# A two-block transformer kernel on one core: smaller first input pieces, dummy products on a zeroed tile, and a new order of the index products, query products and index scores

**Profiler page.** The page is one execution under the profiler, slowest core; times in us unless marked ns, Lnnn a source line. Parts: engine busy times, 40 slices in busy tenths (PEclk is TensorE's granted clock), DMA queues, the critical chain, the costliest instruction groups (busy, mean ns, idle before and its releaser), DMA issues.

```text
span 2469.4 us, 31870 instructions
## 1 busy us (share of the span) xinstructions
PE 2432.3 (98%) x12368; PEld 1988.7 (81%) x12368; DVE 1116.9 (45%) x2116; ACT 1030.1 (42%) x1544; POOL 1258.2 (51%) x1662
## 2 busy tenths in 40 slices
PE   8999999999999999999999999999999999999998
PEld 6777878888777787888888888877977788888887
DVE  6865765222795586422332113198266423211102
ACT  5344576333524477532443323332366533322321
POOL 5533544555553554455555554585443455555553
PEclk9999999999999999999999999999999999999999
DMA  4232212222222212122322222332222222222222
GB/s 154 91 104 76 74 65 72 94 95 101 91 89 73 86 57 79 70 102 94 111 94 94 100 97 86 137 111 69 86 78 69 69 96 101 90 98 94 99 97 85
DMA packets 64689, 224.30 MB, mean 91 GB/s; under 512 B 7399, under 2 KB 10983, under 8 KB 64412
## 3 DMA queue, kind: packets, MB, share of 16 engines
q1 hardware_dynamic: 62908, 216.49, 25.4%
q0 software_dynamic: 1632, 5.78, 0.7%
HBM read 219.57 MB, written 3.99 MB: 91 GB/s over the span
## 4 chain that ended last, share of the span: by engine, by line
PE 87%; DVE 7%; ACT 4%; issue 1%; DMA 0%; SPq 0%; DVEq 0%; ACTq 0%
PE proj L186 76%; PE att L186 1%; PE proj L871 1%; DVE h_low L537 1%; PE att L895 1%; PE att L850 1%; DVE hT L543 1%; PE att L906 1%; PE att L861 1%; PE att L2141 1%; PE att L965 1%; ACT b_logits L2503 1%; ACT weight_high L133 0%; ACT probs L1107 0%; PE att L951 0%
## 5 line engine op out<-in xcount | busy, mean ns | idle before, releaser
L163 POOL TENSOR_TENSOR weight_low<-ring,weight_high 128x256 fp32r<-128x256 f32 x1584 | 1230.3, 808 | 1151.4 <-ACT weight_high L133 1128.0
L186 PE MATMUL proj<-h_high,weight_high 128*128 128x512 f32 x2000 | 787.5, 394 | 7.6 <-ACT raw L1006 3.8
L186 PE MATMUL proj<-h_high,weight_low 128*128 128x512 f32 x2000 | 778.8, 389 | 0.0
L186 PE MATMUL proj<-h_low,weight_high 128*128 128x512 f32 x2000 | 778.8, 389 | 0.0
L133 ACT ACTIVATE weight_high<-ring 128x1024 fp32r<-128x1024 f32 x391 | 411.8, 1054 | 407.5 <-PE proj L186 379.4
L186 PEld LDWEIGHTS proj<-h_high,weight_high 128*128 128x128 f32 x2000 | 375.4, 188 | 102.7 <-ACT sq_ L1006 5.3
L186 PEld LDWEIGHTS proj<-h_low,weight_high 128*128 128x128 f32 x2000 | 375.4, 188 | 78.8
L186 PEld LDWEIGHTS proj<-h_high,weight_low 128*128 128x128 f32 x2000 | 375.6, 188 | 75.3
L2739 DVE TENSOR_TENSOR b_big<-proj,b_big 128x512 f32<-128x512 f32 x42 | 29.0, 691 | 376.3 <-PE proj L186 376.3
L186 PE MATMUL proj<-b_act_high,weight_high 128*128 128x512 f32 (+1 forms) x352 | 134.9, 383 | 0.0
L186 PE MATMUL proj<-b_act_high,weight_low 128*128 128x512 f32 (+1 forms) x352 | 134.6, 382 | 0.0
(11 more groups left out here) (504 smaller groups left out, 3542.6 us busy)
## 6 DMA issues: line engine op xcount, KB each, us to landing
ring<-in_stream SPq DMA_DIRECT2D x396, 512.0 KB, 3.2
xT<-in_x SPq DMA_DIRECT2D x4, 512.0 KB, 7.0
idx<-gate_rows POOLq DMA_DIRECT2D x8, 256.0 KB, 4.3
out<-hT SPq DMA_DIRECT2D x8, 256.0 KB, 2.2
bias_rows<-bias_row SPq DMA_DIRECT2D x2, 512.0 KB
b_logits<-in_mem POOLq DMA_DIRECT2D x1, 1024.0 KB, 7.1
bias_rows<-bias_row SPq DMA_DIRECT2D x1, 768.0 KB
consts<-in_const SPq DMA_DIRECT2D x1, 576.0 KB, 10.4
```

Of the source, the lines that this page charges most:

```text
L163: self.s_low.on(pool.tensor_tensor(self.low[:, c % self.slots, cols], self.raw[:, c % self.slots, cols], self.high[:, c % HIGH, cols], ALU ...
L186: mm = pe.matmul(out, a, b, start=(k == 0 and i == 0), stop=(k == n - 1 and i == 2))
```

**Old kernel.**

| what | value |
|---|---|
| median of 3 runs | 2470.19 us (2466.86 to 2471.57) |
| the profiled execution, its own time | 2471.23 us |
| its span in the trace | 2469.4 us |
| PE busy | 2432.3 us (98%) |
| PE weight loads busy | 1988.7 us (81%) |
| DVE busy | 1116.9 us (45%) |
| ACT busy | 1030.1 us (42%) |
| POOL busy | 1258.2 us (51%) |
| granted TensorE clock, mean | 0.997 of full speed |
| chain that ended last | PE 87%, DVE 7%, ACT 4%, issue 1% |

**Computes.**

```python
h = rms_norm(x, norm_w)
p = h @ w_in                                   # (512, 1024) @ (1024, all columns)
(dsa_q, dsa_ckv, dsa_krope, idx_q, idx_k, idx_w, dsa_z, ...) = jnp.split(p, splits, axis=-1)
...
c_kv = rms_norm(c_kv, kv_norm_w)
iq, ik, k_rope, q_rope = partial_rope(...)     # each of the four
score = jnp.einsum('bth,bths->bts', iwb,
                   jax.nn.relu(jnp.einsum('bthd,bsd->bths', iqb, ik)))
score = jnp.where(causal[None], score, -jnp.inf)
_, sel = lax.top_k(score, topk)                # topk = 128 keys of each query
...
logits = jnp.einsum('bthf,btkf->bthk', qb, kv_sel)
p = jax.nn.softmax(logits, axis=-1)
...
branches = jnp.stack([y_a * jax.nn.silu(dsa_z), y_b * jax.nn.silu(sb_z),
                      y_c * jax.nn.silu(ml_z)], axis=2)
...
return x + (mixed @ w_out).astype(x.dtype)
```

**Patch.** It does these things. The input comes in five pieces (1, 1, 2, 2 and 2 tiles) where it came in four of 2, and the first weight chunk in two halves, each rounded on its own. VectorE zeroes the first tile of `h_high`, and TensorE multiplies it by itself 13 times ahead of the first layer's products. The fourth index product, `idx3`, becomes a lead product of both layers, scaled on VectorE. In the first layer TensorE takes up the sum of squares in the third lead product in place of the second, and ScalarE rounds the second weight chunk ahead of the squares. The products `q1`, `q2`, `q3` come ahead of the first eight index scores and `za0` ahead of the last four; ScalarE's emptying, its ReLUs and its gate logarithms follow in a new order, in which the logarithms stand ahead of `za0`. The rows of the gates are taken in the search's fourth round where it was the sixth, and the turned key in the sixth where it was the fifth.

```diff
 RAW, HIGH = 4, 3
 PIECES = 4
-X_PARTS = 4
+X_PARTS = [(0, 1), (1, 2), (2, 4), (4, 6), (6, 8)]
 HALF = 256
...
         self.n_high += 1
-    def round_first(self, act):
-
-        act.wait_ge(self.s_load[0].sem, 16)
-        for i in range(PIECES):
+    def load_first(self, sp, half, src):
+        cols = slice(half * UNIT // 2, (half + 1) * UNIT // 2)
+        signal = (self.s_first_half, self.s_load[0])[half]
+        signal.on(sp.dma_start(self.raw[:, 0, cols], src[:, cols]), 16)
+
+    def round_first(self, act, half):
+
+        act.wait_ge((self.s_first_half, self.s_load[0])[half].sem, 16)
+        for i in range(half * PIECES // 2, (half + 1) * PIECES // 2):
             cols = slice(i * UNIT // PIECES, (i + 1) * UNIT // PIECES)
             self.s_high.on(act.activation(self.high[:, 0, cols], self.raw[:, 0, cols], ACT.Copy))
...
     toep = lambda i: [(f"toep{i}", "a")] if l == 0 else []
-    g = [("idx0", OWN), ("ms", "a"), ("idx1", OWN)] if l == 0 else [("ms", "a"), ("idx0", OWN), ("idx1", OWN)]
-    g += [("idx2", OWN), ("idx3", "a"), ("q0", "a"), ("iwt", "a"), ("q1", "a"), ("cms", "a"), ("q2", "a")]
-    g += toep(0) + [("q3", "a")] + toep(1)
-    g += [(f"za{i}", "a") for i in range(4)]
+    lead = [(f"idx{i}", OWN) for i in range(4)]
+    g = lead[0:2] + [("ms", "a")] + lead[2:4] if l == 0 else [("ms", "a")] + lead
+    g += [("q0", "a"), ("q1", "a"), ("iwt", "a"), ("q2", "a"), ("cms", "a"), ("q3", "a"), ("za0", "a")]
+    g += toep(0) + [("za1", "a")] + toep(1) + [("za2", "a"), ("za3", "a")]
     g += [(f"zb{i}", "a") for i in range(4)] + [("at", "a")]
     for i in range(4):
...
     tile_of.update({f"b.{n}": f"b.{t}" for n, t in block_tile_of().items()})
     S.G = Groups(groups, S.proj, s_done, {"a": s_a, "v": s_v})
-    S.W = Weights(tiles, S.G, tile_of, RAW, ring, high, low, s_load, s_used, s_high, s_low)
+    S.W = Weights(tiles, S.G, tile_of, RAW, ring, high, low, sem("s_first_half"), s_load, s_used, s_high, s_low)
     return S
...
 NORMS = ["0", "1", "ffn1", "mix", "ffn2", "fin2"]
 SPLIT_NORMS = NORMS[:5]
+WARM_UP = 13
...
     high, low, _ = lead
-    total, spread = ((1, 3), (1, 5)) if n == NORMS[0] else ((0, KD - 2), (1, 0))
+    total, spread = ((2, 3), (2, 5)) if n == NORMS[0] else ((0, KD - 2), (1, 0))
     def ready(k):
...
 def norm_root(S, act, n, name):
-    S.W.round(act, name)
+    S.W.round(act, "idx1" if n == NORMS[0] else name)
     bank = S.G.whole(act, name)
     act.wait_ge(S.s_h.sem, KD * NORMS.index(n))
...
         high, _, weights = lead_of(0)
         for k in range(KD):
-            act.wait_ge(S.s_x[k * X_PARTS // KD].sem, 16)
+            for i, (a, _) in enumerate(X_PARTS):
+                if a == k:
+                    act.wait_ge(S.s_x[i].sem, 16)
             S.s_lh.on(act.activation(high[:, k, :], xT[:, k, :], ACT.Copy, scale=weights[:, k:k + 1]))
-            if k == 1:
-                W.round_first(act)
+            if k in (0, 2):
+                W.round_first(act, k // 2)
+        W.round_one(act)
         for k in range(KD):
             S.s_sq.on(act.activation(square_place(S, NORMS[0], k), xT[:, k, :], ACT.Square))
-            if k == 1:
+            if k == 3:
                 W.round_one(act)
-        act.wait_ge(S.s_set.sem, 3)
+        act.wait_ge(S.s_set.sem, 4)
     def spread(sp, step):
...
         begin(l)
+        def warm_up(pe):
+
+            pe.wait_ge(S.s_set.sem, 1)
+            for _ in range(WARM_UP):
+                pe.matmul(att[3][:, :], S.h_high[:, 0, 0:P], S.h_high[:, 0, :], start=True, stop=True)
+
         def dense(name, ready=None):
             out = G.open(pe, name)
-            if name == "idx3":
+            if name == "q0":
                 ready = lambda k: pe.wait_ge(S.s_hl.sem, KD * l + k + 1)
             W.product(pe, name, out[:, :], h_parts, ready=ready)
...
                                   start=True, stop=True))
-        lead_product(S, pe, NORMS[l], "idx0", 0, lead_of(l), "ms")
-        lead_product(S, pe, NORMS[l], "idx1", 1, lead_of(l), "ms")
-        lead_product(S, pe, NORMS[l], "idx2", 2, lead_of(l), "ms")
-        dense("idx3")
+        if l == 0:
+            warm_up(pe)
+        for i in range(4):
+            lead_product(S, pe, NORMS[l], f"idx{i}", i, lead_of(l), "ms")
         dense("q0")
+        dense("q1")
         out = G.open(pe, "iwt")
-        pe.wait_ge(s_led.sem, s_led.base + 4)
+        pe.wait_ge(s_led.sem, s_led.base + 5)
         for b in range(TB):
             tr = pe.transpose(out[:, b * SMALL:(b + 1) * SMALL], misc[GATE:GATE + SMALL, b * P:(b + 1) * P],
                               ident[GATE:GATE + SMALL, GATE:GATE + SMALL])
         G.close(tr)
-        dense("q1")
+        dense("q2")
         out = G.open(pe, "cms")
         pe.wait_ge(s_csq.sem, s_csq.base + 1)
         G.close(pe.matmul(out[:, :], ones, csq, start=True, stop=True))
+        dense("q3")
         pe.wait_ge(s_ridx.sem, s_ridx.base + 3)
         index_scores(SC[0:8])
-        dense("q2")
+        dense("za0")
         if l == 0:
             toeplitz(pe, 0)
         pe.wait_ge(s_relu.sem, s_relu.base + 4)
         index_scores(SC[8:12])
-        dense("q3")
+        dense("za1")
         if l == 0:
             toeplitz(pe, 1)
-        for i in range(4):
-            dense(f"za{i}")
+        dense("za2")
+        dense("za3")
         for i in range(4):
             dense(f"zb{i}")
...
         norm_copy(S, act, NORMS[l])
-        act.wait_ge(s_led.sem, s_led.base + 4)
+        move("q0", dq[:, 0, :], scale=HD ** -0.5)
+        act.wait_ge(s_led.sem, s_led.base + 5)
         s_ir.on(act.activation(g_i, misc[GATE:GATE + ML_H, :], ACT.Identity, bias=vecs[GATE:GATE + ML_H, 45:46]))
-        move("idx3", idx[:, 3, :])
-        settle(act, s_a)
         s_csq.on(act.activation(csq, ckv, ACT.Square))
-        move("q0", dq[:, 0, :], scale=HD ** -0.5)
+        move("q1", dq[:, 1, :], scale=HD ** -0.5)
         W.round(act, "iwt")
         bank = G.whole(act, "iwt")[:, 0:TB * SMALL].rearrange("p (a b) -> p a b", b=SMALL)
         G.empty(act.activation(iwt[:], bank[:, :, SMALL - IDX_H:SMALL], ACT.Copy), "iwt")
+        move("q2", dq[:, 2, :], scale=HD ** -0.5)
+        move("cms", rstd[:], ACT.Sqrt, scale=1.0 / P, bias=S.eps)
+        move("q3", dq[:, 3, :], scale=HD ** -0.5)
+        index_relu(0, 8)
         act.wait_ge(s_forget.sem, s_forget.base + 1)
         s_ir.on(act.activation(g_f, g_f, ACT.Identity, bias=vecs[0:ML_H, 46:47]))
-        move("q1", dq[:, 1, :], scale=HD ** -0.5)
-        move("cms", rstd[:], ACT.Sqrt, scale=1.0 / P, bias=S.eps)
-        index_relu(0, 8)
-        move("q2", dq[:, 2, :], scale=HD ** -0.5)
-        toep_row(0)
-        index_relu(8, 12)
-        move("q3", dq[:, 3, :], scale=HD ** -0.5)
-        toep_row(1)
         act.preload_act_table_set("natural_log_exp_and_others")
         settle(act, s_ir)
...
         settle(act, s_ac)
         s_ln.on(act.activation(g_sum, g_sum, ACT.Ln, bias=1.0))
-        for i in range(4):
-            move(f"za{i}", za[:, i, :], ACT.Silu)
+        move("za0", za[:, 0, :], ACT.Silu)
+        toep_row(0)
+        index_relu(8, 12)
+        move("za1", za[:, 1, :], ACT.Silu)
+        toep_row(1)
+        move("za2", za[:, 2, :], ACT.Silu)
+        move("za3", za[:, 3, :], ACT.Silu)
         for i in range(4):
             move(f"zb{i}", zb[:, i, :], ACT.Silu)
...
     def first_vector(dve):
+        S.s_set.on(dve.memset(S.h_high[:, 0, :].bitcast(F32), 0.0))
         S.s_set.on(dve.memset(S.eps, EPS))
         S.s_set.on(dve.memset(S.eps2, EPS * EPS))
...
         s_led.on(dve.tensor_tensor(ik, att[2][0:64, :], rstd[0:64, :], ALU.mult))
         s_led.on(dve.tensor_tensor(misc[KEY:P, :], att[2][KEY:P, :], rstd[KEY:P, :], ALU.mult))
+        G.whole(dve, "idx3")
+        s_led.on(dve.tensor_tensor(idx[:, 3, :], att[3][:, :], rstd[:], ALU.mult))
         settle(dve, s_led)
         if l == 0:
...
             if i == 1:
                 latent()
-            if i == 4:
+            if i == 3:
+                gate_rows()
+            if i == 5:
                 turn_key()
-            if i == 5:
-                gate_rows()
             if 9 <= i <= 12:
                 turn_query(i - 9)
...
         for i, b in enumerate((3, 1, 2)):
-            W.rest(pool, ("q2", "q3", "q3")[i])
+            W.rest(pool, ("q3", "za0", "za1")[i])
             pool.wait_ge(s_scused.sem, s_scused.base + IDX_H * (i + 1))
             s_masked.on(triangle(score[:, OQ[b] + b * P:OQ[b] + (b + 1) * P], ALU.is_ge, -1, DROPPED))
...
             @block.sync
             def _(sp):
-                n = KD // X_PARTS
                 S.s_in_vecs.on(sp.dma_start(one["both_vecs"][:], A["vec"]), 16)
-                for i in range(X_PARTS):
-                    S.s_x[i].on(sp.dma_start(S.xT[:, n * i:n * i + n, :], A["x"][:, n * i:n * i + n, :]), 16)
-                    if i == 0:
-                        S.W.load(sp, 0, A["stream"][0])
+                for i, (a, b) in enumerate(X_PARTS):
```

(14 more changed lines are left out.)

**After the run.** New time over old: 1.008, so slower.

| | median | profiled execution | span in the trace |
|---|---|---|---|
| before, 5 runs | 2469.63 us (2466.86 to 2471.57) | 2471.23 us | 2469.4 us |
| after, 5 runs | 2489.33 us (2487.28 to 2491.03) | 2489.33 us | 2487.6 us |

The ratio is 1.008, with a 95% interval of 1.0069 to 1.0091: the change costs about 20 us.

The account below looks back on a forecast made before the run. It took TensorE, busy for 98% of the span, to set the end: 2470.2 - 3.8 gained + 8 lost (1.8 + 2 + 4), about 2474 us. With some lateness perhaps hidden, likeliest 2473.5 us, range 2467.5 to 2478.5.

Parts of the forecast that it names:

- The search's end had 9.9 us to spare in the first layer and 10.1 at most: End of the search against TensorE: its slack was put at only 9.9 us in the first layer, 10.1 at most.
- Two products ahead of the scores make the search about 11 us late: Ahead of the index scores: two products of about 5.6 us start the search some 11 us later against TensorE.
- the logarithms and the SiLU ahead of the last four ReLUs: ScalarE: last four ReLUs stand behind eight ReLUs, two table loads, three logarithm steps and the first SiLU, about 3 us more.
- The search ends 2 us too late for the logits in the first layer and 4 in the second: Search's end: late by about 2 us in the first layer and 4 in the second, which comes through to TensorE.
- TensorE waits 1.8 us for the bank of `za0`: First layer: `za1` needs the bank that the first SiLU empties, so TensorE stands still for about 1.8 us.
- The first layer gains about 3.8 us at its head: Head of the first layer: four gains, from two waits removed, half-clock matmuls gone and earlier rounding, together about 3.8 us.
- The 0.9 us for low clock behind the wait for the sum of squares: First layer's head: four matmuls of 0.63 us at half clock, where 0.39 is usual, go with the wait, about 0.9 us.

**Why the prediction was wrong.**

It forecast 2473.5 us, a small loss, and the kernel took 2489.33 us. The likeliest time leaned the right way, though a loss of over 0.2% got a chance of only 0.37; and the mechanism, a search that ends too late because two products were moved ahead of the index scores, was right. The place where the lateness first reaches TensorE was not.

The main cause of the loss: the four queries are turned by VectorE inside the search, and the turn uses the value tile `dv` as its scratch. ScalarE may therefore not empty the first value bank into `dv` before the last turn. In the kernel before, that turn ended at 144.92 us, the bank was empty at 146.50 and wanted at 150.60 us, about 4.1 us to spare. With the search some 10 us later the turn ended at 154.71 us, and TensorE stood still for 7.12 us in the first layer and 8.45 us in the second, with 2.2 and 2.5 us more at about half clock behind it. With another scratch for the turn, and ScalarE no longer waiting for the turns, the kernel took 2475.77 us, 7.3 us above the kernel before on the same chip where the full change stood 19.7 above: 12.4 of the 19.7 us are this one dependence. That is less than the 20.3 us that the two waits and their clock amount to, because without them the logits, the next consumer of the search, begin to wait: TensorE's wait behind the first softmax grew from 2.1 to 7.3 us in the two layers, with low clock behind it.

The prediction, point by point:

- The search's end had 9.9 us to spare in the first layer and 10.1 at most: true of the logits, but this is the step that failed. It took the logits for the first to wait for the late search. The search sends another signal on its way, the last turned query, which frees the scratch tile, and ScalarE's emptying of the value bank had only about 4.1 us to spare there. The lateness of 11.6 us less 4.1 is 7.5, near the wait of 7.12 us that the trace shows. The slack of a chain was read at its last instruction and not at every signal that it sends on its way.
- Two products ahead of the scores make the search about 11 us late, and the logarithms some 3 more, less 1.8 for TensorE's own wait in the first layer: near the mark. Against TensorE's first `kk` product, a later point of its work that the change leaves in place, the search began 11.6 us later in the first layer (10.0 us later in time, with TensorE 1.5 ahead) and 13.2 in the second (21.1 us later, with TensorE 7.9 behind). With the new order alone, on the old head, the kernel took 2488.33 us, 19.9 us above the kernel before, so the order accounts for the loss.
- Of this the logarithms and the SiLU ahead of the last four ReLUs were to make about 3 us: somewhat less. With the logarithms moved behind `za1` the search was 2.5 us less late against TensorE in the second layer and 0.9 in the first, or 2.0 with TensorE's wait for `za0` counted; 10.7 us stayed in both, about what the two products take. That kernel took 2486.77 us, 18.4 us above the kernel before, so this is the smaller part.
- The search ends 2 us too late for the logits in the first layer and 4 in the second: about right once it can be seen. With the queries turned four rounds sooner these waits were 1.7 and 4.7 us, and that kernel took 2476.49 us. With another scratch they were 2.5 and 2.8 us. In the full change they are hidden, since TensorE has already lost more than that at the value bank.
- TensorE waits 1.8 us for the bank of `za0`: measured 1.07 us.
- The first layer gains about 3.8 us at its head: mis-sized. By the first `kk` product TensorE was 1.5 us ahead, or 2.6 without the wait for `za0`, but with the new order alone on the old head it was 0.85 us ahead there too, so the head itself added 0.7 us where the sum gave it 3.3 (the other 0.5 is the order's). Even that is within the spread of executions: in three kernels with this same head that product started at 116.60, 116.90 and 118.14 us. The 0.9 us for low clock behind the wait for the sum of squares came from one trace; with the order alone the same wait, 1.93 us, had a granted clock of 1.00 from 20 to 32 us behind it, where the kernel before had 0.77 and 0.80 from 20 to 28. And what the head added was gone at the value bank: the product that waited for it started at 156.34 us in the full change and at 156.43 with the order alone. The two kernels, at 1.008 and 1.0082 of the kernel before, differ by less than their intervals. No run here varied the input pieces or the dummy products alone.
- Missing from the sum was the clock behind the waits that the change puts in. Behind TensorE's wait at the value bank the granted clock was 0.55 from 156.4 to 161 us, and a matmul took 0.63 us against 0.39. The Trainium skill (TensorE: Matmul & The Clock Gate, Part 1) has a gate with two states, half and full rate, and says under "HAM oscillation" that a long enough wait between groups of matmuls makes the next group start at the low one. The trace agrees: 0.55 and 0.50 behind the two long waits of the full change, and 1.00 again from 161 and from 775 us. Behind a shorter wait of 3.5 us in the kernel with another scratch the next group began at full clock and fell later, so there the measurement goes beyond what the Trainium skill says.

**What to carry to other kernels.**

Before work is moved ahead of a long chain, list every signal that the chain sends on its way, with who waits for it and how much time is left there; the smallest of these slacks is the limit, not the slack at the chain's end. A borrowed scratch tile is such a signal: its next owner waits for the borrower, although no data passes between them. And a gain ahead of a wait that another engine ends is worth only as much as it makes that other engine finish sooner, until the wait is gone.

**What the runs showed of the hardware that was not expected.**

The clock can fall after the work has come back. In the kernel whose turn has a scratch of its own, TensorE waited 3.5 us for the bank behind the first softmax. Its granted clock from that wait on (the same columns as above):

```profile
core 0: us, PE busy (x), PEclk, DMA share, GB/s
172.50:175.90 3.40, 0.00 (x0) 1.00 0.00 0
176.00:176.70 0.70, 0.70 (x6) 1.00 0.00 0
176.80:180.00 3.20, 3.20 (x18) 0.50 0.00 0
180.00:184.00 4.00, 4.00 (x35) 0.98 0.25 78
```

The first matmuls behind the wait still ran at full clock, and the fall to 0.50 came from about 0.8 us after the work resumed, for about 3 us. Behind the wait of 7.12 us in the full change the clock had fallen before the work came back: it was 1.00 until 153 us and 0.50 from 154, and the work resumed at 156.34.

VectorE's additions and GpSimd's subtractions take longer side by side. Rows of the changed kernel, GpSimd first:

```profile
137.98 4.18 POOL L169 TENSOR_TENSOR weight_low<-ring,weight_high 128x256 fp32r<-128x256 f32 x4 [2.36 <-ACT weight_high L134]
...
155.88 5.56 POOL L169 TENSOR_TENSOR weight_low<-ring,weight_high 128x256 fp32r<-128x256 f32 x8 [13.72 <-ACT weight_high L134]
...
140.45 1.11 DVE L1282 TENSOR_TENSOR dq<-dq,dv 128x512 f32<-128x512 f32 x1
...
147.45 0.69 DVE L1282 TENSOR_TENSOR dq<-dq,dv 128x512 f32<-128x512 f32 x1
...
156.85 0.69 DVE L1351 MAX8 top<-raw 128x8 f32<-128x512 f32 x1
```

The same VectorE addition takes 1.11 us while GpSimd subtracts and 0.69 us while it is idle, and GpSimd's four subtractions take 4.18 us there, while eight of them take 5.56 us (2.8 for four) beside the search's own steps such as the `MAX8` shown. This would make the length of the search depend on where its turns stand against GpSimd's work, but no run here varied that alone.
